# Raw x by features into the first products, its inverse root applied to their results, and the first weight tile on ScalarE's queue

**Profiler page.** The page is one execution under the profiler, slowest core; times in us unless marked ns, Lnnn a source line. Parts: engine busy times, 40 slices in busy tenths (PEclk is TensorE's granted clock), DMA queues, the critical chain, the costliest instruction groups (busy, mean ns, idle before and its releaser), DMA issues.

```text
span 421.3 us, 5291 instructions; the slowest of 8 cores (412.6 to 421.3 us)
## 1 busy us (share of the span) xinstructions
PE 343.6 (82%) x2150; PEld 149.0 (35%) x2152; DVE 149.4 (35%) x365; ACT 71.3 (17%) x133; POOL 91.0 (22%) x102
## 2 busy tenths in 40 slices
PE   6899998999989986999996797895816866466694
PEld 2668754555555432333332233442200100011111
DVE  0211287222284422111102227434389987300001
ACT  3103374024461101000001111322120000000000
POOL 1000004510000001000000000103465565566430
PEclk9799999999999996999998999979975555555579
DMA  8999999999823848999999999999699999999991
GB/s 210 324 335 303 245 336 330 344 331 329 301 101 113 282 131 274 286 319 345 332 347 331 342 341 331 328 337 281 260 260 316 315 312 320 310 310 328 297 321 42
DMA packets 22649, 122.17 MB, mean 290 GB/s; under 512 B 2656, under 2 KB 3168, under 8 KB 12384
## 3 DMA queue, kind: packets, MB, share of 16 engines
q1 hardware_dynamic: 13120, 88.07, 64.5%
q0 software_dynamic: 9216, 33.56, 25.6%
q10 hardware_dynamic: 288, 0.20, 0.1%
HBM read 121.56 MB, written 0.13 MB: 289 GB/s over the span
## 4 chain that ended last, share of the span: by engine, by line
PE 22%; DMA 17%; issue 12%; POOL 12%; DVE 4%; POOLq 0%; SPq 0%; ACT 0%; DVEq 0%
DMA ring<-in_stream 17%; PE psum L373 16%; POOL ring L1147 11%; PE psum L368 1%; PE psum L389 1%; PE psum L748 0%; SPq L334 0%; DVE ring L1564 0%; PE psum L380 0%; PE psum L646 0%; PE psum L583 0%; PE psum L670 0%; PE psum L669 0%; PE psum L397 0%; POOLq L1147 0%
## 5 line engine op out<-in xcount | busy, mean ns | idle before, releaser
L380 PE MATMUL psum<-ring,arena 128*32 128x256 f32 x448 | 45.6, 509 | 25.8 <-DMA ring<-in_v,arena 16.5
L373 PE MATMUL psum<-ring,xT 128*64 128x512 f32 x256 | 60.9, 626 | 1.6 <-DMA ring<-in_stream 0.8
L847 PE MATMUL psum<-arena 128*128 128x512 bf16 x62 | 31.4, 609 | 23.7 <-DVE ring L1564 22.8
L1564 DVE SCALAR_TENSOR_TENSOR ring<-ring,psum 128x1024 f32<-128x1024 f32 x32 | 38.5, 1220 | 7.2 <-DMA ring<-in_u,arena 6.9
L1147 POOL DMA_INDIRECT ring<-in_u,arena x32 | 32.5, 1015 | 29.0 <-issue 21.8
L373 PE MATMUL psum<-ring,arena 128*64 128x512 f32 x160 | 37.3, 597 | 0.0
L1147 POOL DMA_INDIRECT ring<-in_v,arena x32 | 32.1, 1004 | 23.5 <-issue 23.5
L380 PEld LDWEIGHTS psum<-ring,arena 128*32 128x32 f32 x448 | 11.6, 126 | 57.7 <-DMA ring<-in_v,arena 39.8
L368 PE MATMUL psum<-zeros 128*128 128x512 bf16 x94 | 31.0, 461 | 1.0 <-DVE zeros L1165 1.0
L373 PEld LDWEIGHTS psum<-ring,xT 128*64 128x64 f32 x256 | 18.2, 143 | 37.4 <-issue 34.2
L450 PE MATMUL psum<-ring,arena 128*128 128x512 f32 x64 | 30.0, 604 | 0.0
(11 more groups left out here) (320 smaller groups left out, 348.8 us busy)
## 6 DMA issues: line engine op xcount, KB each, us to landing
ring<-in_stream SPq DMA_DIRECT2D x79, 1024.0 KB, 28.1
consts<-in_consts SPq DMA_DIRECT2D x1, 1177.5 KB, 16.8
arena<-in_x SPq DMA_DIRECT2D x2, 512.0 KB, 5.5
arena<-in_keys SPq DMA_DIRECT2D x2, 512.0 KB, 33.8
rows<-in_rows SPq DMA_DIRECT2D x2, 384.0 KB, 31.7
ring<-in_u,arena POOLq DMA_INDIRECT x32, 10.7
ring<-in_v,arena POOLq DMA_INDIRECT x32, 11.3
h<-in_x_last SPq DMA_DIRECT2D x1, 256.0 KB, 34.0
```

The source lines that it names most:

```text
L373: mm = mm_(bank[b][c * L:(c + 1) * L, :], lhsT, w[:, c * HALF:(c + 1) * HALF], start=first, stop=last)
L380: mm = mm_(bank[b][rs, 0:QUART], lhsT, w[:, q * QUART:(q + 1) * QUART], start=first, stop=last)
L847: mm = mm_(psum[n % 2][:, c * HALF:(c + 1) * HALF], part_sum[:, n % PAIRS, :], xparts[:, c * HALF:(c + 1) * HALF], start=True, stop=True)
L1564: V.scalar_tensor_tensor(row, row, 1.0, psum[n % 2][:, :], ALU.mult, ALU.mult, accum_out=dots[:, n:n + 1]).then_inc(S["dot_done"], 1)
```

**Starting point.**

| | before |
|---|---|
| time, median of 3 | 422.27 us (421.86 to 423.27) |
| profiled execution, its time and span | 423.13 us, 421.3 us |
| spans of the eight cores | 412.6 to 421.3 us |
| busy: PE, DVE, ACT, POOL | 343.6, 149.4, 71.3, 91.0 us |
| DMA | 122.17 MB, mean 290 GB/s; 335 GB/s from 20 to 30 us |
| L418, k and v products, 128x256 each | x128, 29.3 us busy |
| L380, products on four groups of 32 columns, 128x256 each | x448, 45.6 us busy |
| L450, f and i products (the filling), 128x512 each | x64, 30.0 us busy |

**Reference program.**

```python
def rms_norm(x, w):
    xf = x * rsqrt(mean(x * x, axis=-1, keepdims=True) + 1e-6)
    return xf * w

hn = rms_norm(x, pre_mix_norm)               # [256, 1024]
proj = einsum('btd,dc->btc', hn, w_in)       # k and v (512 each), a and b (4 each), f, i, q, z, ...
qkv = silu(causal_depthwise_conv(proj[..., qkv], gdn_conv))   # 4 taps along the tokens
beta = sigmoid(b);  g = -exp(a_log) * softplus(a + dt_bias)
# then a chunked delta rule and a gated recurrence, an MLP, the second block's
# convolutions, and a layer that gathers 128 expert rows per token
```

**Modification.** x is given twice: by features (`xT`, with the norm weight in its first 8 columns) and by tokens. `xT` is scaled by the norm weight alone on VectorE and is used at once as `hT`. The transposes and the scaled copy of x are gone. The inverse roots come from the second copy, loaded later, and multiply results: through a row over tokens for k and v (`rs_row`, a product of ones with a diagonal), and as a scalar per token elsewhere. The a and b product is spread on four groups of 32 columns and summed by `quadsum`. The first weight tile goes out on ScalarE's queue.

```diff
 # SyncE
-            for t in range(NT):
-                sp.dma_start(xw[:, t, :], x_in[t * P:(t + 1) * P, :]).then_inc(x_in_sem[t], 16)
-                if t == 0:
-                    sp.dma_start(consts[:, 0:P], consts_in[:, 0:P]).then_inc(S["ident_in"], 16)
+            sp.dma_start(x_first[:, 0:KD + 2 * T], xT_in[:, 0:KD + 2 * T]).then_inc(x_in_sem[0], 16)
+            sp.dma_start(x_first[:, KD + 2 * T:], xT_in[:, KD + 2 * T:]).then_inc(x_in_sem[1], 16)
+            sp.dma_start(ring[:, 1, :], stream_in[0][:, D:]).then_inc(slot_full[0], 16)
             sp.dma_start(cols[:, :], cols_in).then_inc(S["cols_in"], 16)
...
                 if g == 2:
-                    sp.dma_start(consts[:, P:], consts_in[:, P:]).then_inc(S["consts_in"], 16)
+                    sp.dma_start(consts[:, 0:3 * P], consts_in[:, 0:3 * P]).then_inc(S["ident_in"], 16)
+                    sp.dma_start(xw.rearrange("p t d -> p (t d)"), x_in).then_inc(S["x_tok"], 16)
+                if g == 4:
+                    sp.dma_start(consts[:, 3 * P:], consts_in[:, 3 * P:]).then_inc(S["consts_in"], 16)
 # TensorE
-            keep_warm(14)
-            pe.wait_ge(S["ident_in"], 16)
-            for t in range(NT):
-                pe.wait_ge(S["normed_done"], t + 1)
-                for k in range(KD):
-                    mm = nc.tensor.transpose(bank[k // 2][:, k % 2 * T + t * P:k % 2 * T + (t + 1) * P],
-                                             normed[:, t, k * P:(k + 1) * P], ident)
...
+            keep_warm(13)
             for b in range(4, 8):
                 open_bank(b)
-            pe.wait_ge(S["hT_out"], KD)
+            keep_warm(1, 0)
             for k in range(KD):
-                w = tile(G_KV + k)
+                pe.wait_ge(S["hT_out"], k + 1)
+                if k:
+                    w = tile(G_KV + k)
+                else:
+                    pe.wait_ge(S["first_in"], 16)
+                    w = ring[:, 0, :]
...
-                if k == 1:
-                    for n in range(KD):
-                        mm = mm_(bank[0][0:8, 0:T], wab[:, n, :], hT[:, n, :], start=n == 0, stop=n == KD - 1)
+                if k == 2:
+                    pe.wait_ge(S["hT_out"], KD)
+                    pe.wait_ge(S["cols_in"], 16)
+                    for i in range(2):
+                        for j in range(4):
+                            mm = mm_(bank[0][j * OWN:j * OWN + 8, 0:T], wab[:, 4 * i + j, :], hT[:, 4 * i + j, :], start=i == 0, stop=i == 1)
...
                 if k == 4:
+                    pe.wait_ge(S["ab_dve"], 2)
+                    for t in range(NT):
+                        mm_(bank[3][:, t * P:(t + 1) * P], ones, rs_diag_x[:, t, :], start=True, stop=True)
+                    for c in range(2):
+                        mm = mm_(bank[3][c * L:(c + 1) * L, T:T + 1], ident[:, L:P], rstd_x[:, 1:2], start=True, stop=True)
+                    mm.then_inc(S["ab_full"], 1)
+                if k == 5:
                     pe.wait_ge(S["consts_in"], 16)
                     pe.wait_ge(S["gdec_done"], 1)
...
-            fill(8)
+            fill(10)
 # ScalarE
+            act.dma_start(ring[:, 0, :], stream_in[0][:, 0:D]).then_inc(S["first_in"], 16)
+            act.wait_ge(S["x_tok"], 16)
...
-            act.wait_ge(tiles_done, G_KV + 8)
             for m in range(2 * NH):
-                A(conv[:, m, :], bank[4 + m // 2][:, m % 2 * T:(m % 2 + 1) * T], ACT.Copy,
+                if m % 2 == 0:
+                    act.wait_ge(S["gcum_out"], m // 2 + 3)
+                A(conv[:, m, :], raw[:, m, :], ACT.Copy,
                   scale=col("gdn_conv", (NH + m) * GDN_TAPS + 3)).then_inc(S["tap_out"], 1)
...
-            A(qrow, bank[6], ACT.Copy).then_inc(S["qrow_out"], 1)
+            A(qrow, bank[6], ACT.Copy, scale=rstd_x[:, 1:2]).then_inc(S["qrow_out"], 1)
 # VectorE
-            for t in range(NT):
-                dve.wait_ge(S["x_rstd"], t + 1)
-                V.tensor_scalar(normed[:, t, :], xw[:, t, :], rstd_x[:, t:t + 1], None, ALU.mult).then_inc(S["normed_done"], 1)
...
+            for k in range(KD):
+                if k in (0, 2):
+                    dve.wait_ge(x_in_sem[k // 2], 16)
+                V.tensor_scalar(hT[:, k, :], hT[:, k, :], x_gain[:, k:k + 1], None, ALU.mult).then_inc(S["hT_out"], 1)
...
+            V.tensor_tensor(rs_diag_x, over(ident, NT), spread(rstd_x, P), ALU.mult).then_inc(S["ab_dve"], 1)
...
+            V.tensor_copy(rs_row, bank[3][:, 0:T]).then_inc(S["gcum_out"], 1)
+            dve.wait_ge(S["gcum_out"], 2)
+            dve.wait_ge(tiles_done, G_KV + 8)
+            for b in range(NH):
+                V.tensor_tensor(raw[:, 2 * b:2 * b + 2, :], bank[4 + b].rearrange("p (m t) -> p m t", m=2), over(rs_row, 2), ALU.mult)\
+                    .then_inc(S["gcum_out"], 1)
...
-                        src = bank[4 + m // 2][:, i % 2 * T:(i % 2 + 1) * T]
+                        src = raw[:, i, :]
```

More of the change, by code:

```diff
@@ L75 @@
 _at = 0
-for _name, _n in (("pre_mix", 8), ("head_norm", 8), ("pre_mlp", 8), ("mix2", 8), ("gdn_conv", 12 * GDN_TAPS),
+for _name, _n in (("head_norm", 8), ("pre_mlp", 8), ("mix2", 8), ("gdn_conv", 12 * GDN_TAPS),
                   ("sc_conv", 4 * SC_TAPS), ("cf_conv", 4 * CF_TAPS), ("cf_b", 4), ("ln_g", 4), ("ln_b", 4),
@@ L84 @@
 _at = 0
-for _name, _n in (("ident", P), ("ones", P), ("pairsum", P), ("quadsum", P), ("split_sum", OWN), ("tri", P), ("same", P), ("upper", P),
+for _name, _n in (("ident", P), ("ones", P), ("quadsum", P), ("pairsum", P), ("split_sum", OWN), ("tri", P), ("same", P), ("upper", P),
                   ("ident64", CH), ("last_own", P), ("last_even", P), ("last_odd", P),
@@ L94, with build @@
 N_EMB, N_MIXED, N_PRE_MLP, N_MLP, N_MIX2, N_FFN2, N_FINAL = range(7)
-def build(nc, x_in, x_last_in, halo_in, cols_in, consts_in, rows_in, rows_q_in, keys_in, stream_in, u_in, v_in, out):
+def build(nc, x_in, xT_in, x_last_in, halo_in, cols_in, consts_in, rows_in, rows_q_in, keys_in, stream_in, u_in, v_in, out):
     ctx = ExitStack()
@@ L119, in build @@
         zero_bf = zeros[:, :].bitcast(BF16)
-        ARENA = 12800
+        ARENA = 12808
         arena = sb("arena", [P, ARENA])
@@ L140, in build @@
         xw = area(NT, D)
-        normed = area(NT, D)
+        rs_row = area(T)
+        rs_diag_x = area(NT, P)
+        ab_rows = area(T)
+        taken[0] = 3 * D
+        xsq = area(D)
+        taken[0] = 0
+        raw = area(2 * NH, T)
         taken[0] = 0
@@ L146, in build @@
         fsb = area(NT, HALF)
+        x_gain = area(KD)
         hT = area(KD, T)
+        x_first = arena[:, taken[0] - KD * T - KD:taken[0]]
         conv = area(2 * NH, T)
@@ L268, in small @@
             return stat[:, stat_at[0] - n:stat_at[0]]
-        ssq_x, ms_x, rstd_x = small(2), small(2), small(2)
+        ssq_x, ms_x, rstd_x, rstd_last, abr = small(2), small(2), small(2), small(1), small(16)
         neghalf = small(16)
@@ L282, in build @@
         lnbeta = logs[:, 8:16]
-        names = """ident_in consts_in cols_in zeroed x_sq x_rstd normed_done xT_full hT_out tap_out conv_out
+        names = """ident_in consts_in cols_in zeroed x_sq x_rstd first_in hT_out tap_out conv_out
             silu_out f_dve kv_tr_full kv_tok_out ksq_out ab_full gdec_done gcum_full gcum_out
@@ L294, in build @@
             out_done act_step dve_step pool_step ab_dve ab_act cf_ready cf_act decay_act fi_out sig_out
-            side_in late_in""".split()
+            side_in late_in x_tok""".split()
         S = {n: sem(n) for n in names}
@@ L327, in load_keys @@
                              keys_in[:, half * KD * N_KEYS:(half + 1) * KD * N_KEYS]).then_inc(done, 16)
-            for g in range(0, G_END, 2):
+            for g in range(2, G_END, 2):
                 if g >= R:
@@ L400, in _ @@
             pe.wait_ge(S["zeroed"], 1)
-            keep_warm(14)
-            pe.wait_ge(S["ident_in"], 16)
-            for t in range(NT):
-                pe.wait_ge(S["normed_done"], t + 1)
-                for k in range(KD):
-                    mm = nc.tensor.transpose(bank[k // 2][:, k % 2 * T + t * P:k % 2 * T + (t + 1) * P],
-                                             normed[:, t, k * P:(k + 1) * P], ident)
-                    if t == NT - 1 and k % 2:
-                        mm.then_inc(S["xT_full"], 1)
+            keep_warm(13)
             for b in range(4, 8):
                 open_bank(b)
-            pe.wait_ge(S["hT_out"], KD)
+            keep_warm(1, 0)
             wab = cols[:, COLS["wab"]:COLS["wab"] + KD * 8].rearrange("p (k n) -> p k n", k=KD)
             for k in range(KD):
-                w = tile(G_KV + k)
+                pe.wait_ge(S["hT_out"], k + 1)
[4 more added lines that the diff above has]
+                    w = ring[:, 0, :]
                 for m in range(2 * NH):
@@ L420, in _ @@
                 mm.then_inc(tiles_done, 1)
-                if k == 1:
-                    for n in range(KD):
```

(58 more changed lines are left out.)

**Forecast.** TensorE bounds to about 113 us, dependent steps with the ring full to 165, later the stream. Gains 6.1 plus 2.0 less 0.7 make 7.4; less 1.2, net 6.2: 416.1 us, range 412.5 to 420.3.

**Outcome.** New time over old: 0.987, so faster.

The changed kernel took 416.17, 417.42 and 418.45 us, the kernel before 422.77 us (median of four, 421.86 to 424.32). The ratio is 0.987, 95% interval 0.9834 to 0.9906: 5.5 us less. Run again twice on other chips as marks for experiments, the same kernel gave ratios of 0.9814 and 0.9833 (7.8 and 7.0 us). Executions in which the cores of a die had a lower granted clock, as a fourth one of the changed kernel (438.12 us), are left out of times and ratios, but for the first four experiments: on their chip most cores fell to it between 162 and 172 us with every kernel, so only marks ahead of 160 us are compared there.

The account below looks back on a forecast made before the run.

Parts of the forecast that it names:

- The gain reaches the end whole: From 110 to 130 us DMA engines idle 12.8 us; TensorE's early gain shortens that stretch and arrives whole, net 6.2 us.
- The start would come at 9.5 us: First k and v products: possible at 8.6 us, probably 9.5 through xT, first tiles and shared bandwidth, from 15.64; gain 6.1.
- The prologue of 18 warming products: Kernel start: eighteen warming products take 7.6 us, where fourteen took 5.90, so k and v products could start at 8.6.
- The a and b product would gain 2.0 us: The a and b product on four column groups: 3.62 us becomes about 1.6; roots row and companions cost about 0.7.
- Filling: Two more fills cover four multiplies ahead of the convolution but are missing in the inverse's last level: about 1.2 us lost.
- The sum: Whole kernel: gains of 7.4 us, about 1.2 given back, net 6.2 us, so 416.1 us.
- The second copy of x is free: Early load of 1.05 MB, 3.2 us of DMA; with 7.4 makes 10.6, inside 12.8 us idle, so free.
- The way to a slower kernel: Late first tiles leave 2 us of start gain, fills cost 1.8, 3.2 us DMA reaches the end: about 424; slower 0.06.

Follow-up runs that it names:

- the first four experiments: Changed kernel with sixteen more warming products; a and b product in one column group; x loaded once more; tile 0 on SyncE: 431.41, 431.19, 430.28, 431.87 us beside 434.56 before.

**Why the prediction held, and where its terms were off.**

The forecast was 416.1 us, 6.2 less than before; measured were 5.5 us less, and 7.8 and 7.0 in two further comparisons. The main cause is the earlier start of the k and v products on TensorE: 8.3 us in place of 14.85 (means of the cores), because they wait for one piece of x and one weight tile, not for a norm, sixteen transposes and eight evictions. With that start alone put back to 15.0 us by warming products, the kernel took 418.64 us against 412.75 changed and 419.99 before: 5.9 of 7.2 us were gone.

- **The gain reaches the end whole, since the DMA engines stand idle with the ring full between 110 and 165 us.** Right, and shown. The shift was 6.8 us at the last k and v product, at the start of the MLP and in the routing; idle DMA time from 110 to 170 us fell from 23.2 to 14.3 us. Three changes that delayed the start came out at the end: what was 4.3 us at the last k and v product was 5.9 to 6.3 at the end, 3.5 us was 3.6 to 4.1, and 1.95 us was 2.1 to 2.4.
- **The start would come at 9.5 us, a gain of 6.1.** The mechanism was right, the term was put together wrongly. The products started at 8.3 us, so the start gained 6.6; but TensorE then stood still, 1.9 us for the second tile on the slowest core. With sixteen more warming products, which held the start back to 10.6 us, the last k and v product came only 0.4 us later. The start was worth some 4.6 us (14.85 less about 10.2), 1.5 less than forecast.
- **The prologue of 18 warming products would take 7.6 us.** It took 5.9 us on the slowest core (0.99 to 6.92): the products cost 0.42 us each at first and 0.22 later. The error had no effect, as xT landed after it, at 8.1.
- **The a and b product would gain 2.0 us, the row of inverse roots with its companions cost 0.7.** The a and b product went from 3.62 to 1.05 us, where 1.6 was forecast, a gain of 2.6. The additions cost 1.1: 0.61 for the row, 0.28 for its companions, and 0.22 more for the product that sums the four column groups. Net 1.5 for 1.3. With the a and b product alone back in one column group the last k and v product and the MLP run came 1.7 us later. The Trainium skill, page TensorEngine Tiling (Array Packing), section Theoretical Speedup, allows up to four times for a dimension of 32 or less; measured here 3.4 times.
- **Filling (products run between dependent steps) moved ahead would be missing in the last level of the triangular inverse and lose 1.2 us.** It lost nothing, and this is the step that was wrong in kind. The wait before the next dependent product is 0.86 us before and after, with two instructions of filling in place of six. The four multiplies that the filling was moved for took their 2.48 us while TensorE had work, and the filling taken away at the end had covered no wait.
- **The clock was left out.** On the slowest core the two tiles behind the first wait took 8.83 us after the change, where the first two took 7.62 before it, for 7.14 at full clock. Over the eight cores it went the other way: before the change the first two tiles took 7.6 us on average, 0.5 above the price at full clock, and after it the slowest core alone had such a loss. The start of 4.6, the 1.5 of the a and b product and these 0.5 add up to 6.6 of the 6.8 us seen at the last k and v product.
- **The sum.** The forecast of 6.2 us lay close because its errors nearly cancel: 1.5 too much for the start, against 1.2 too much for the loss in the inverse, 0.2 too little for the a and b product and 0.5 for the clock. That part is luck.
- **The second copy of x is free.** This was argued from the idle DMA time later on, and the argument is incomplete. The copy in the changed kernel makes no tile late that TensorE waits for: no core waited for the fifth tile or a later one of the k and v products. But one more copy at the same place cost 2.1 to 2.4 us, although 14 us of idle DMA time were to be had: the load stood ahead of a tile that was wanted soon. The changed kernel without its second copy was not run.
- **The way to a slower kernel, tiles late behind each other and a stream that is never slack**, had half a point. The first tiles do set the pace up to 20 us. The stream has slack all the same.

What the forecast did not see is how much hung on the first weight tile being there early. With that tile back on SyncE's queue, behind xT and in one load with the second tile, the kernel took 415.67 us against 411.61 changed and 418.64 before: 4.1 of the 7.0 us by these medians, 3.6 by the ratios. The tile landed with the second one at about 12 us, not at 8. TensorE waited 4.15 us for it on the slowest core, and the granted clock there fell to 0.50 and averaged 0.83 from 8 to 28 us. So without the tile's own queue and place, the missing norm and transposes give a start at 11.7 us and about half of the gain. The Trainium skill, page DMA: Bandwidth & Descriptors, section Queues, rings and completion order, says that each DMA engine goes round robin between the queues that have work for it; the traces agree that two queues share the engines, as the first piece of xT landed in 7.0 us with the tile beside it and in 4.1 us without. The same page of the Trainium skill, section Issuing engines are not separate DMA queues, says that issuing from several engines only saves the time of issuing. Here an issue takes 0.4 us, and moving the tile was worth 3.6 to 4.1 us; but that run moved both the queue and the place in the order, and whether the tile first on SyncE's queue would do as well was not tried. So it is not shown how much of this the queue gives and how much the place.

It stays open whether the end really shifts a little more than the early marks (5.9 to 6.3 us for 4.3 in the kernel with the start put back) or whether this is scatter; the intervals allow both. That the profiled executions show 6.8 us up to the routing and 6.0 at the end is within the spread of the cores too.

**What to carry to other kernels.**

Moving a scale per row behind a product lets the product start on raw data; it paid here because TensorE is the engine that everything up to the next idle stretch of the DMA engines waits for. Price such an early start by when the second and third weight tile land, not by when the first product can run: time won ahead of a wait is lost in the wait, and the wait may cost clock on top. Don't call added bytes free because the stream is idle later: here 1.05 MB ahead of a tile that was wanted soon cost 2.1 to 2.4 us. A load that must be early belongs ahead of the backlog; here it went first on a second queue, which slowed the head of the other one.

**What the runs showed of the hardware.**

- Two queues share the DMA engines: with 512 KB on ScalarE's queue beside it, the 260 KB at the head of SyncE's queue landed after 7.0 us, and after 4.1 without it (core 3 of two kernels; 5.7 to 9.8 against 3.2 to 5.4 over all cores).
- After a wait of 4.15 us TensorE's granted clock averaged 0.83 from 8 to 28 us, with 0.50 (1.2 GHz) from 12 to 16 us and 1.00 (2.4 GHz) from 18 on, and three tiles took 13.06 us for 10.5; on the core of the changed kernel that waited 1.85 and 0.71 us it was 1.00. The length of the wait alone does not tell: on two cores a wait of 1.7 and 2.1 us went with a tile of 5.38 us in place of 3.69, and on others waits of 1.9, 2.5 and 3.5 us went with none. The Trainium skill, page TensorE: Matmul & The Clock Gate, section HAM oscillation — how this bites in real kernels, has waits for DMA drop the clock; the trace of the core that waited 4.15 us agrees.
- 128x512 warming products in bf16 cost 0.42 us at the very start and 0.22 us later (37 in 8.15 us), so a delay built from them must be priced at the clock it will meet.
